# The prompt's compressed attention inside the compressing stage of one decoder step

### What is the reference?

```python
def masked_softmax(s, mask):
    p = jax.nn.softmax(jnp.where(mask, s, NEG), axis=-1)
    return jnp.where(mask, p, 0.0)

def attend_shared(q, k, v, mask):
    s = jnp.einsum('bthgd,bkhd->bthgk', q, k, preferred_element_type=jnp.float32) * HEAD_DIM ** -0.5
    p = masked_softmax(s, mask)
    return jnp.einsum('bthgk,bkhd->bthgd', p.astype(v.dtype), v), p

def compress_blocks(raw, pe, w1, b1, w2, b2):
    ...
    hid = jax.nn.silu(jnp.einsum('bclhd,ldf->bchf', blk, w1) + b1)
    return jnp.einsum('bchf,fd->bchd', hid, w2) + b2

def compressed_branch(q_c, raw_k, raw_v, pos, cmp_args):
    kc, vc = compress_kv(raw_k, raw_v, *cmp_args)
    nc = kc.shape[1]
    vis = (jnp.arange(nc)[None, :] + 1) * CMP_BLOCK - 1 <= pos[:, None]
    return attend_shared(q_c, kc, vc, vis[None, :, None, None, :])

def combine_branches(gate_logits, o_cmp, o_slc, o_win):
    ...
    o = g[..., 0:1] * o_cmp + g[..., 1:2] * o_slc + g[..., 2:3] * o_win
```

### What was edited?

The prompt's compressed scores, softmax and turned probabilities are made inside the compressing stage, behind its third, fourth and sixth group of pages: the scores now have the 16 blocks of both key heads (32 rows) as the stationary operand and 512 queries as the moving one, and are turned twice. What they need is loaded in that stage, into space of its own that held the prompt's pages; the zeros for spare rows are also stored there. Two loops are unrolled. Attention begins with its first pair of heads, and the eight products of the branch stand in its first four steps, two in each; ScalarE copies the even ones into `y`, VectorE the odd ones.

```diff
...
+    k.prompt_pages = sb("prompt_pages", [P, N_PROMPT])[:]
+    own = Carve(k.prompt_pages, 0, N_PROMPT)
+    k.cmp_PT, k.cmp_V, k.cmp_K = own.take([P, NT, P]), own.take([P, 512]), own.take([P, 32])
+    k.cmp_slot, k.mask_diag, k.mask_neg = own.take([P, 8]), own.take([P, P]), own.take([P, P])
...
+        visn, vis, spread = part.take([P, NT, 16]), part.take([P, NT, 16]), part.take([16, P])
+        beside = Carve(k.arena, A_PROMPT, A_PAGES2)
+        Pc, zeros = beside.take([P, NT, P]), beside.take([P, D])
+        mc, lc = beside.take([P, NT, 8]), beside.take([P, NT, 8])
+        sT = k.cmp_PT.rearrange("p t q -> p (t q)")
+        cS, cT = ps("cmp_scores", [P, 2, 512]), ps("cmp_turned", [P, 2, 512])
...
+            for dst, src in ((visn, "cmp_mask"), (vis, "cmp_vis"), (spread, "spread16"), (k.cmp_slot, "slot_mask"),
+                             (k.mask_diag, "mask_diag"), (k.mask_neg, "mask_neg")):
+                sp.dma_start(dst, d[src]).then_inc(c_consts, 16)
...
+            sp.wait_ge(zeros_ready, 1)
+            sp.dma_start(d["x1"][NTOK:NTOK + P], zeros).then_inc(filled, 16)
+            sp.dma_start(d["acc"][NTOK:NTOK + P], zeros).then_inc(filled, 16)
+            sp.wait_ge(filled, 32)
...
+            g.wait_ge(first_summed, 1)
+            g.memset(zeros, 0.0)
+            g.drain().then_inc(zeros_ready, 1)
...
+            def prompt_scores():
+                pe.wait_ge(c_consts, 16 * 6)
+                pe.wait_ge(kbd_ready, 1)
+                nc.tensor.matmul(cT[:, 0, 0:P], spread, k.vc_p[:].rearrange("p h e -> p (h e)"), start=True, stop=True)
+                for half in range(2):
+                    for c in range(4):
+                        mm = nc.tensor.matmul(cS[c * 32:c * 32 + 32, half], k.cmp_K, k.qT[:, c, half * 512:(half + 1) * 512],
+                                              start=True, stop=True)
+                mm.then_inc(c_scores, 1)
+
+            def turn_scores():
+                pe.wait_ge(c_copied, 1)
+                pe.wait_ge(vbd_ready, 1)
+                for t in range(NT):
+                    mm = nc.tensor.transpose(cT[:, t // 4, (t % 4) * P:(t % 4 + 1) * P], sT[:, t * P:(t + 1) * P], k.ident[:])
+                mm.then_inc(c_turned, 1)
+
+            def turn_probs():
+                pe.wait_ge(c_probs, 1)
+                for t in range(NT):
+                    mm = nc.tensor.transpose(cS[:, t // 4, (t % 4) * P:(t % 4 + 1) * P], Pc[:, t], k.ident[:])
+                mm.then_inc(p_turned, 1)
+
             for gr in range(2 * NS):
                 step(gr // 2, gr % 2, gr % NB, gr // NB, None)
+                if gr == 2:
+                    prompt_scores()
+                if gr == 3:
+                    turn_scores()
+                if gr == 5:
+                    turn_probs()
...
-                with (act.If(last) if last is not None else ExitStack()):
+                if not last:
                     group_pages(act, b + 1 + h, 1 - h, x, ACT_PAGES, pages_loaded)
 
-            groups(act, step)
+            for gr in range(2 * NS):
+                step(gr // 2, gr % 2, gr % NB, gr // NB, gr + NB >= 2 * NS)
+                if gr == 2:
+                    act.wait_ge(c_scores, 1)
+                    nc.scalar.copy(sT, cS[:].rearrange("p a b -> p (a b)")).then_inc(c_copied, 1)
+                if gr == 3:
+                    act.wait_ge(c_shift, 1)
+                    nc.scalar.activation(Pc, Pc, ACT.Exp, scale=SCALE).then_inc(c_exp, 1)
...
-            with v.Fori(0, NS) as b:
+            v.memset(k.cmp_K, 0.0)
+            v.drain()
+            nc.vector.tensor_copy(k.cmp_K[0:64, 0:16], k.kcT_p[0:64])
+            nc.vector.tensor_copy(k.cmp_K[64:P, 16:32], k.kcT_p[64:P])
+            v.drain().then_inc(kbd_ready, 1)
+
+            def sample_kv(b):
                 v.wait_ge(kv_in_psum, b + 2)
...
+                nc.vector.tensor_scalar(k.kcT_s[:, b], pk[:, 0:P], b2k[:, 0:1], None, ALU.add)
+                nc.vector.tensor_tensor(k.vc_s[:, b], pv[:, 0:P].rearrange("p (h e) -> p h e", h=2),
                                         bcast(b2v[:].rearrange("p (a e) -> p a e", a=1), [P, 2, HD]), ALU.add)
                 v.drain().then_inc(kv_copied, 1)
+
+            sample_kv(0)
+            v.wait_ge(c_consts, 16 * 6)
+            v.wait_ge(c_scores, 1)
+            for c in range(4):
+                nc.vector.tensor_tensor(k.cmp_V[:, c * P:(c + 1) * P].rearrange("p (h e) -> p h e", e=HD),
+                                        cT[:, 0, 0:P].rearrange("p (h e) -> p h e", e=HD),
+                                        bcast(k.cmp_slot[:, 2 * c:2 * c + 2].rearrange("p (h a) -> p h a", a=1), [P, 2, HD]), ALU.mult)
+            v.drain().then_inc(vbd_ready, 1)
+            nc.vector.tensor_scalar(k.mask_diag, k.mask_diag, -1.0, None, ALU.mult)
+            nc.vector.tensor_scalar(k.mask_neg, k.mask_neg, -1.0, None, ALU.mult)
+            v.wait_ge(c_turned, 1)
+            hs = Pc.rearrange("p t (h j) -> p t h j", j=16)
+            n8 = [P, NT, 8, 16]
+            nc.vector.tensor_tensor(hs, cT[:].rearrange("p a (b h j) -> p (a b) h j", h=8, j=16),
+                                    bcast(visn.rearrange("p t (a j) -> p t a j", a=1), n8), ALU.add)
+            v.drain()
+            nc.vector.tensor_reduce(mc, hs, AX.X, ALU.max)
+            v.drain()
+            nc.vector.tensor_tensor(hs, hs, bcast(mc.rearrange("p t (h a) -> p t h a", a=1), n8), ALU.subtract)
+            v.drain().then_inc(c_shift, 1)
+            v.wait_ge(c_exp, 1)
+            nc.vector.tensor_reduce(lc, hs, AX.X, ALU.add)
+            v.drain()
+            nc.vector.tensor_tensor(hs, hs, bcast(vis.rearrange("p t (a j) -> p t a j", a=1), n8), ALU.mult)
+            nc.vector.reciprocal(lc, lc)
+            v.drain()
+            nc.vector.tensor_tensor(lc, lc, k.gd[:, 0:NT, 0:8], ALU.mult)
+            v.drain()
+            nc.vector.tensor_tensor(hs, hs, bcast(lc.rearrange("p t (h a) -> p t h a", a=1), n8), ALU.mult)
+            v.drain().then_inc(c_probs, 1)
+            sample_kv(1)
+            v.wait_ge(p_turned, 1)
+            nc.vector.tensor_copy(sT, cS[:].rearrange("p a b -> p (a b)"))
+            for b in range(2, NS):
+                sample_kv(b)
...
-        Pc, PcT = sb("cmp_probs", [P, NT, P]), sb("cmp_probsT", [P, NT, P])
-        PT = [[sb(f"probsT{gr}", [P, NT, P]) for gr in range(2)], [Pc, PcT]]
+        PT = [[sb(f"probsT{a}{gr}", [P, NT, P]) for gr in range(2)] for a in range(2)]
         y = sb("nsa_y", [P, NT, 512])
...
-            sp.wait_ge(masks_ready, 1)
-            for dst, src in ((mask_sel[:, SEQ - P:SEQ], "mask_diag"), (mask_win[:, WK - P:WK], "mask_diag"),
-                             (mask_win[:, 0:P], "mask_neg"), (visn[:], "cmp_mask"), (vis[:], "cmp_vis"),
-                             (spread[:], "spread16"), (slot[:], "slot_mask")):
-                sp.dma_start(dst, d[src]).then_inc(consts, 16)
             for v_sb, rows in zip(V, (d["kv_sel_prompt"], d["kv_win_all"][0:SEQ])):
                 sp.dma_start(v_sb[:], rows.rearrange("(t p) c -> p t c", p=P)[:, :, P:KV]).then_inc(v_loaded, 16)
-            sp.wait_ge(zeros_ready, 1)
-            sp.dma_start(d["x1"][NTOK:NTOK + P], zeros).then_inc(filled, 16)
-            sp.dma_start(d["acc"][NTOK:NTOK + P], zeros).then_inc(filled, 16)
             load_window(sp, k, d)
...
+                if s == 4:
+                    pe.wait_ge(y_start, NT)
...
-            pe.wait_ge(y_free, 1)
-            for t in range(NT):
-                for c in range(4):
-                    mm = nc.tensor.matmul(pS[0][:, t // 4, (t % 4) * P + c * 32:(t % 4) * P + c * 32 + 32],
-                                          k.qT[:, c, t * P:(t + 1) * P], kbd[:], start=True, stop=True)
-            mm.then_inc(c_scores, 1)
-            pe.wait_ge(c_probs, 1)
-            for t in range(NT):
-                mm = nc.tensor.transpose(pT[:, t // 4, (t % 4) * P:(t % 4 + 1) * P], Pc[:, t], k.ident[:])
-            mm.then_inc(c_turned, 1)
-            pe.wait_ge(c_turned_sb, 1)
-            for t in range(NT):
-                if t >= 2:
-                    pe.wait_ge(y_start, t - 1)
-                nc.tensor.matmul(pS[1][:, t % 2], PcT[:, t], vbd[:], start=True, stop=True).then_inc(c_out, 1)
-            pe.wait_ge(y_start, NT)
+            def compressed(t):
+                if t:
+                    pe.wait_ge(y_start, t)
+                nc.tensor.matmul(pO[1][:], k.cmp_PT[:, t], k.cmp_V, start=True, stop=True).then_inc(c_out, 1)
+
             scores(0)
             for s in range(NP_ + 1):
                 if s + 1 < NP_:
                     scores(s + 1)
+                if s < NT // 2:
+                    compressed(2 * s)
                 if s < NP_:
                     turn(s, 0)
+                if s < NT // 2:
+                    compressed(2 * s + 1)
...
-            v.drain().then_inc(masks_ready, 1)
-            v.memset(kbd[:], 0.0)
-            v.drain()
```

(88 more changed lines are left out.)

### Where does the old version spend its time?

How to read it: one execution, slowest core, us unless ns; L and a number is a source line. 1 busy time by engine, 2 the same in 40 slices (tenths; PEclk the granted TensorE clock), 3 DMA queues, 4 the chain that set the end, 5 groups by cost and what they waited for, 6 DMA issues and landing times. The chain is left out here.

```text
span 2264.3 us, 37577 instructions
## 1 busy us (share of the span) xinstructions
PE 2078.6 (92%) x11843; PEld 1514.9 (67%) x11843; DVE 787.5 (35%) x2156; ACT 468.9 (21%) x1071; POOL 344.9 (15%) x400
## 2 busy tenths in 40 slices
PE   7999997999999699997599888699999999999996
PEld 5667664879999456775345435477777777777772
DVE  3443443660000356663346776211111111111114
ACT  1111112330000166661211000011111111111113
POOL 0000000113320021111000000122222222222212
PEclk9999998999999589997799999799999999999997
DMA  7101103659884800005142000599999999999996
GB/s 266 53 30 37 53 24 117 172 176 312 286 283 129 200 11 11 7 11 224 54 143 92 30 19 29 228 344 349 360 352 349 359 362 358 349 353 357 355 319 195
DMA packets 185277, 439.18 MB, mean 194 GB/s; under 512 B 49837, under 2 KB 121462, under 8 KB 158746
## 3 DMA queue, kind: packets, MB, share of 16 engines
q1 hardware_dynamic: 133426, 330.63, 39.6%
q0 software_dynamic: 25248, 83.06, 14.2%
q10 hardware_dynamic: 26496, 24.13, 3.3%
HBM read 383.02 MB, written 69.78 MB: 200 GB/s over the span
## 5 line engine op out<-in xcount | busy, mean ns | idle before, releaser
L2793 PE MATMUL e_pG<-e_gate,e_xT 128*128 128x256 f32 x1072 | 244.8, 382 | 1.1 <-ACT e_xT L2846 1.1
L2793 PE MATMUL e_pG<-e_up,e_xT 128*128 128x256 f32 x1072 | 242.3, 379 | 0.0
L2807 PE MATMUL e_pY<-e_down,e_hT 128*128 128x512 f32 x536 | 241.2, 593 | 0.5 <-ACT e_hT L2863 0.5
L2793 PEld LDWEIGHTS e_pG<-e_up,e_xT 128*128 128x128 f32 x1072 | 203.7, 190 | 27.7
L1119 PE MATMUL ph<-arena,weight_room 128*128 128x128 f32 x1920 | 219.1, 277 | 0.9 <-DMA arena<-i_cache_kv_cmp 0.9
L1119 PEld LDWEIGHTS ph<-arena,weight_room 128*128 128x128 f32 x1920 | 217.6, 194 | 1.6 <-DMA arena<-i_cache_kv_cmp 1.0
L2793 PEld LDWEIGHTS e_pG<-e_gate,e_xT 128*128 128x128 f32 x1072 | 200.5, 192 | 26.5 <-ACT e_xT L2846 1.6
L2736 POOL DMA_INDIRECT s_acc<-e_y,add_rows x67 | 106.0, 1583 | 572.8 <-ACT e_y L2880 567.1
L2922 DVE TENSOR_TENSOR e_h<-e_silu,e_pG 128x256 f32<-128x256 f32 x67 | 28.2, 421 | 436.1 <-ACT e_silu L2859 436.1
L2807 PEld LDWEIGHTS e_pY<-e_down,e_hT 128*128 128x128 f32 x536 | 96.8, 190 | 96.9 <-issue 96.8
L2196 PE MATMUL r_pO<-weight_room,mixT 128*128 128x512 f32 x256 | 114.3, 605 | 2.4 <-ACTq L2329 2.4
(11 more groups left out here) (572 smaller groups left out, 2796.3 us busy)
## 6 DMA issues: line engine op xcount, KB each, us to landing
e_gate<-i_exp_gate SPq DMA_DIRECT2D x67, 1024.0 KB, 6.8
e_up<-i_exp_up SPq DMA_DIRECT2D x67, 1024.0 KB, 8.8
e_down<-i_exp_down SPq DMA_DIRECT2D x67, 1024.0 KB, 7.9
arena<-i_cache_kv_cmp SPq DMA_DIRECT2D x216, 128.0 KB, 4.9
arena<-i_cache_kv_cmp ACTq DMA_DIRECT2D x184, 128.0 KB, 6.6
arena<-i_cache_kv_cmp POOLq DMA_DIRECT2D x112, 128.0 KB, 5.7
arena<-i_w_in SPq DMA_DIRECT2D x3, 2048.0 KB, 16.1
weight_room<-i_x SPq DMA_DIRECT2D x8, 512.0 KB
```

The costliest lines, as they stand in the source:

```text
L2793: mm = nc.tensor.matmul(pG[u][:, at:at + FE], xT[u][:, c], w[u][:, c], start=(c == 0), stop=(c == DC - 1))
L2807: mm = nc.tensor.matmul(pY[u][:, h], hT[u][:, f], wd[u][:, f, h * 512:(h + 1) * 512], start=(f == 0), stop=(f == 1))
```

### How long did it take before?

| | us |
|---|---|
| median of 3 runs | 2266.26 |
| lowest, highest | 2265.95, 2268.46 |
| the profiled execution's own time | 2266.06 |
| its span in the profile | 2264.3 |
| TensorE busy | 2078.6 (92%) |
| VectorE busy | 787.5 (35%) |
| ScalarE busy | 468.9 (21%) |

### What did the forecast say?

The prediction took a chain, not any engine, to bound the kernel where the change acts: 47.7 us removed, less 3, 6, 12 and 1, leaves 25.7 us gained, so about 2240 us, between 2230 and 2249.

### What happened to the run time?

Change in run time: -1.2%.

| | before | after |
|---|---|---|
| median us (runs) | 2267.36 (4) | 2236.59 (4) |
| lowest, highest | 2265.95, 2269.40 | 2232.94, 2248.43 |
| ratio, 95% interval | | 0.9876 (0.9848 to 0.9903) |
| span of the profiled execution | 2264.3 | 2231.2 |

A forecast was written before the change was run, and what follows sets the result against it.

The forecast's parts named there:

- The chain leaves attention, 3 us of an opening remain: Head of attention: the 47.7 us in which the compressed branch runs alone go; 3 us stay, VectorE still building the masks.
- Work moved to VectorE and ScalarE hides in compressing: Compressing stage: TensorE is busy 29.00 of 29.00 us, VectorE 0.55, ScalarE 1.25, so only work added to TensorE counts.
- TensorE's additions to compressing, 6 us: Compressing stage: two turnings of about 1 us each, one small product, eight score products of 2 to 7 us; 6 taken.
- The products cost 12 us in the steps: Attention's first four steps, two products each: 11.4 us as a loop before, little hidden behind masks and exponentials, so 12.
- 1 us for the values' load: Attention's start: the values wait for rows that took 5.5 us to land, costing 1 us more.
- The way to the other side: Page loads fall behind ScalarE's waits; TensorE waits some 4 us in each of eleven groups, 44 us: 2285; slower 0.04.
- the 25.7 us of the sum: Whole kernel: predicted net gain, 47.7 - 3 - 6 - 12 - 1, giving about 2240 us.

### Why was the prediction right, and where its terms were off?

The main cause of the 30.8 us: a serial stretch of 48.25 us at the head of attention (constants, scores, softmax, turning, products, with the other engines waiting for each in turn) became 2.89 us, since all of it but the products now stands beside the compressing stage, where VectorE and ScalarE have room and TensorE, busy for 29.00 of 29.00 us, pays only for its own added products. That is 45.4 us; 3.0 to 3.5 went back in compressing and 9.8 in attention's first steps, which leaves 32. The medians gave 30.8 in one comparison and 32.7 in another. The forecast was 2240 us, within 2230 to 2249; 2236.6 was measured.

What the stretch held before the change, by TensorE's rows in it:

```profile
741.46 0.79 PE L1352 MATMUL att_pT<-vc_p,spread 16*128 16x128 f32 x2 [7.21 <-DMA slot_mask<-i_slot_mask]
...
743.26 13.86 PE L1408 MATMUL att_pS<-kc_blockdiag,qT 128*128 128x32 f32 x64 [1.00 <-DVEq L1449]
...
767.25 1.97 PE L1413 MATMUL att_pT<-ident,cmp_probs 128*128 128x128 f32 x8 [10.13 <-DVEq L1506]
```

So 7.2 us were a wait for the last constant, 13.9 the scores, 10.1 a wait for the softmax, 2.0 the turning; the products with their copies took another 11.4. The loads of the constants are part of what moved, and no run prices them by themselves.

Point by point:

- *The chain leaves attention, 3 us of an opening remain.* Right: 48.25 to 2.89 us, 45.4 net against 44.7. The first mask waits for VectorE's fills and mask copies, as said.
- *Work moved to VectorE and ScalarE hides in compressing.* Right: VectorE rose from 0.55 to 8.58 us of 29, ScalarE from 1.25 to 4.33, TensorE stayed full.
- *TensorE's additions to compressing, 6 us.* Mis-sized: 3.0 to 3.5 in the two profiles of the changed kernel, up to 4.7 in an experiment with the same stage. The eight score products were put between 2 and 7 us; their 16 instructions of 512 columns took 1.93 us, as long as four of the branch's full-width products took with the products as a loop (1.96), so the four groups of 32 columns ran side by side. The Trainium skill, page "TensorEngine Tiling (Array Packing)", section "Performance Considerations", says that a stationary operand of 32 columns allows column tiling by four; the trace agrees, with 1.93 us for the 16 instructions.
- *The products cost 12 us in the steps, because copies stand ahead of masks and little is hidden.* Near in size: from the first mask to the samples the steps take 257.74 us with the products, 248.39 with them left out, 247.90 before, so 9.4 to 9.8. The first five steps alone took 11.1 us more: the sixth step's mask came 21.05 us after the first one, against 9.90 before (lines below); 1.3 us came back in the steps behind. There TensorE's granted clock was 1.00 from 766 to 774 us, where before the change it had been 0.50 from 784 to 807; that this is why they came back is read from the traces and not tested. The reason given for the 12 us is a part of the matter: a step with two products takes 4.46 us, of which product, copy, product and copy on one bank take 3.65, each waiting for the one before, and the mask and the scores that stand behind VectorE's copy take 0.8. With that copy moved behind the masks a step took 4.54 us, since the copy then waited for the second head's probabilities. Which of the waits is worth how much stays open: no run has two banks in the steps. As a loop over two banks ahead of the steps the eight cost 7.9 us, so laying them into the steps hid nothing, and the loop took 2.2 us less within attention. The sixth step's mask, before and after:

```profile
792.41 0.29 DVE L1463 CUSTOM_DVE_ANT_0 probs<-att_pS,mask_sel 128x128 f32<-128x128 f32 x1 [0.43 <-PE att_pS L1365]
```

```profile
765.77 0.29 DVE L1525 CUSTOM_DVE_ANT_0 probs<-att_pS,mask_sel 128x128 f32<-128x128 f32 x1 [0.19 <-PE att_pS L1442]
```

- *1 us for the values' load.* Not there: the second load was issued at 743.23 and landed 5.7 us later, and the first values, held up by the products, began at 755.18.
- *The way to the other side: page loads held up behind ScalarE's new waits.* It did not come: compressing took 233.79 us against 230.77, and the pages' products show no wait behind the new work.

The mechanism held, and no term was saved by another: all four terms erred on the cautious side (45.4 for 44.7, 3.0 to 3.5 for 6, 9.8 for 12, nothing for 1), which is why the gain was above the 25.7 us of the sum.

The rival that the forecast did not weigh is the clock. Before the change TensorE's granted clock was at half in the head (0.51 on average from 735 to 777 us, with TensorE busy for 23.05 of the 42), and the head's own scores ran at it. With TensorE kept busy by 152 useless transposes, and the chain left in place, the old kernel gained 9.2 us (ratio 0.9961, 0.9944 to 0.9979), 8.3 of them in the head: under a third of the 30.8. So the length of the chain was the main cause, and the clock made part of that length. The 9.2 us are not all that the clock was worth: even so it fell to half for some 7 us of the head and for 23 us of the steps behind. The Trainium skill, page "TensorE: Matmul & The Clock Gate", section "Part 1: The HAM clock gate", says that the array's clock is at half by default and released by activity; the trace agrees in so far as the head's scores fell from 13.86 to 8.37 us once TensorE was kept busy, and does not where the steps behind ran at 0.50 with TensorE busy for 22.69 of 23 us.

What stays open: with the products as a loop the median lies below that of the changed kernel in one comparison (2227.3 against 2236.6), but the two were not measured together, and the changed kernel gave 2229.3 when it was measured again on a chip other than the loop's; only the 2.2 us within attention are shown, from one profile of the loop.

### What carries over to other kernels?

A branch that needs only early results, and mostly engines that a neighbouring stage leaves idle, is worth nearly its whole serial length when it is made inside that stage; price it by what it adds to the engine that is full there (here 3 to 5 us against 48). Products that share one bank with their copies were no filler for this pipelined loop: two banks in a plain loop ahead of it were as cheap, so look at the bank, and at what stands in order behind each copy, before moving such work into steps. An experiment that moves an instruction in an engine's order can put a new wait in the place of the old one: no difference in time then does not show that the old wait was harmless. When a gain is read from one pair of profiles, cut both spans at the same places first: here 4.6 us lost and 5.2 us won lay in stretches whose code had not changed.

### What did the runs show of the hardware?

GpSimd's fill of 4,096 columns (3.51 us, in the run without the products) held up VectorE's copies from SBUF to SBUF: 128 columns took 2.25 us instead of 0.16, until the fill had ended. VectorE's own fill of 896 columns, in the same time, took its usual 0.81. The Trainium skill, page "SBUF — State Buffer", section "SBUF: two separate sides", tells of a port pair that the two engines lock against each other; the trace agrees.

TensorE's clock can stay at half while the engine is full. Before the change attention's steps ran from 784 to 807 us at 0.50 with TensorE busy for 22.69 of 23 us. And in the run with VectorE's copy moved behind the masks, the profiled execution reached compressing at 522.17 us, 20 later than another of the changed kernel (501.62), ahead of any code that differs; its windows there:

```profile
490.00:500.00 10.00, 10.00 (x32) 8.15 (x32) 5.02 (x32) 0.00 (x0) 0.00 (x0) 0.50 1.07 341
500.00:510.00 10.00, 10.00 (x25) 6.31 (x25) 2.32 (x14) 0.00 (x0) 0.00 (x0) 0.50 0.22 66
```

TensorE is busy for all 20 us at a granted clock of 0.50, where the other execution shows 1.00 in the same two windows. The execution took 2251.31 us, against 2225.90 to 2239.16 for its others, and the 20 us by which it came late to compressing are about its distance from them. Not all of these can have been lost in the two windows, since 20 us at half the clock lose at most 10.
